# Products and final sums of the fourth branch, and scaled norm tiles, held in PSUM instead of SBUF

## The diff under test

The product of the fourth branch goes into two banks of `mb` (pairs alternate between banks 0, 1 and 2, 3), the final sum is written over it there, and ScalarE and VectorE make the high and low parts from that copy. VectorE waits for the low parts of the pair that held the banks before. In every norm of this kind but one (`n == 2`) the scaled tiles go to banks of `mb` in turn: two banks for the first two norms, three for the others, with a wait of VectorE until the low part of the tile that held the bank is made. Bank 0 holds the broadcast scale factors. `n == 2` keeps the SBUF ring.

```diff
+        def operand_ring(n, ring):
+            if n == 2:
+                return lambda k, part: ring[:, k % 4, part]
+            banks = {0: (1, 3), 1: (1, 2)}.get(n, (1, 2, 3))
+            return lambda k, part: mb[:, banks[k % len(banks)], part]
...
-                    nc.scalar.copy(xh[:, k, home(n, T)], ring[:, k % 4, 0:T]).then_inc(s_xh, 1)
+                    nc.scalar.copy(xh[:, k, home(n, T)], tile(k, slice(0, T))).then_inc(s_xh, 1)
...
+                    free = 2 if n in (0, 1) else 3
+                    if n != 2 and k >= free:
+                        dve.wait_ge(s_xl, op0[n] + k - free + 1)
...
-                        ins = nc.vector.scalar_tensor_tensor(ring[:, k % 4, part], x[:, k, part], gain(k, i),
+                        ins = nc.vector.scalar_tensor_tensor(tile(k, part), x[:, k, part], gain(k, i),
                                                              mb[:, 0, part], ALU.mult, ALU.mult)
...
-                        src, hi, lo = ring[:, (k - 1) % 4, part], xh[...].bitcast(F32), xl[...]
+                        src, hi, lo = tile(k - 1, part), xh[...].bitcast(F32), xl[...]
...
-                    nc.scalar.mul((brh if k < 4 else xh)[...], mix[:, k, 0:T], 0.5).then_inc(s_mh, 1)
+                    nc.scalar.mul((brh if k < 4 else xh)[...], mixed_pair(l, k // 2)[:, k % 2, :], 0.5)\
+                        .then_inc(s_mh, 1)
...
+        def mixed_pair(l, pair):
+            return mb[:, 2 * (pair % 2):2 * (pair % 2) + 2, 0:layer_T(l)]
...
-                    v.scalar_tensor_tensor(lo[...], mix[:, k, 0:T], 0.5, hi[...].bitcast(F32),
+                    v.scalar_tensor_tensor(lo[...], mixed_pair(l, k // 2)[:, k % 2, :], 0.5,
+                                           hi[...].bitcast(F32),
                                            ALU.mult, ALU.subtract)\
                         .then_inc(s_ml, 1)
...
+                        if b == 3 and pair > 1:
+                            dve.wait_ge(s_ml, 8 * l + 2 * (pair - 1))
...
-                        prod = dst if b == 0 else two(pr2, s_, T)
+                        prod = dst if b == 0 else mixed_pair(l, pair) if b == 3 else two(pr2, s_, T)
...
                         if b == 3:
-                            v.tensor_tensor(dst, dst, prod, ALU.add).then_inc(s_mx, 1)
+                            v.tensor_tensor(prod, dst, prod, ALU.add).then_inc(s_mx, 1)
```

More of the change, by code:

```diff
@@ L1117, in parts @@
             return [slice(0, SEQ)] if T == SEQ else [slice(0, SEQ), slice(SEQ, SEQ + CTX)]
+        def operand_ring(n, ring):
[3 more added lines that the diff above has]
+            return lambda k, part: mb[:, banks[k % len(banks)], part]
         def operand_act(act, n, ring, shift=None, between=None):
             _, T, _ = NORMS[n]
+            tile = operand_ring(n, ring)
             for k in range(KD):
@@ L1130, in operand_act @@
                         dst = xh[:, k, home(n, T) if T == SEQ else part]
-                        ins = nc.scalar.activation(dst, ring[:, k % 4, part], ACT.Identity,
+                        ins = nc.scalar.activation(dst, tile(k, part), ACT.Identity,
                                                    bias=shift(k, i))
@@ L1153, in norm_dve @@
                         here = home(n, T) if T == SEQ else part
-                        src, hi, lo = ring[:, (k - 1) % 4, part], xh[:, k - 1, here].bitcast(F32), xl[:, k - 1, here]
+                        src, hi, lo = tile(k - 1, part), xh[:, k - 1, here].bitcast(F32), xl[:, k - 1, here]
                         if shift is None:
@@ L1832, in mixed_hi @@
                     act.wait_ge(s_mx, 4 * l + k // 2 + 1)
-                    nc.scalar.mul((brh if k < 4 else xh)[:, k, home("layer", T)], mix[:, k, 0:T], 0.5).then_inc(s_mh, 1)
+                    nc.scalar.mul((brh if k < 4 else xh)[:, k, home("layer", T)], mixed_pair(l, k // 2)[:, k % 2, :], 0.5)\
+                        .then_inc(s_mh, 1)
             def before(it, j):
@@ L2148, in mixed_lo @@
                     hi, lo = (brh, brl) if k < 4 else (xh, xl)
-                    v.scalar_tensor_tensor(lo[:, k, home("layer", T)], mix[:, k, 0:T], 0.5, hi[:, k, home("layer", T)].bitcast(F32),
+                    v.scalar_tensor_tensor(lo[:, k, home("layer", T)], mixed_pair(l, k // 2)[:, k % 2, :], 0.5,
+                                           hi[:, k, home("layer", T)].bitcast(F32),
                                            ALU.mult, ALU.subtract)\
```

## What the kernel has to compute

```python
def rms_norm(x, g):
    y = x32 * lax.rsqrt(jnp.mean(x32 * x32, axis=-1, keepdims=True) + EPS)
    return (y * g.astype(jnp.float32)).astype(x.dtype)

def modulate(h, shift, scale):
    return h * (1.0 + scale) + shift
...
    gates = jax.nn.sigmoid(zgate.reshape(b, l, N_BRANCH, D_MODEL))
    ys = jnp.stack([y_four, y_conv, y_gqa, y_diff], axis=2)
    return jnp.sum(gates * ys, axis=2) @ lp["w_out"]
```

## Baseline

| | before |
|---|---|
| time, median of 3 | 2003.64 us (2003.41 to 2009.14) |
| span of the profiled execution | 1998.3 us |
| TensorE matmul busy | 1912.5 us (96%) |
| GpSimd busy | 1108.0 us (55%) |
| VectorE busy | 934.3 us (47%) |
| ScalarE busy | 755.8 us (38%) |

### Profiler output for the unedited kernel

One profiled execution on the slowest core, in us unless ns is written; L12 is line 12 of the kernel. 1 busy time (PEld: TensorE's weight loads), 2 busy tenths in 40 slices (PEclk: granted clock), 3 DMA queues, 4 the chain that ended last, 5 costly groups with the idle time before them and its releaser, 6 DMA issues.

```text
span 1998.3 us, 31484 instructions
## 1 busy us (share of the span) xinstructions
PE 1912.5 (96%) x13077; PEld 1644.2 (82%) x13077; DVE 934.3 (47%) x1688; ACT 755.8 (38%) x1212; POOL 1108.0 (55%) x611
## 2 busy tenths in 40 slices
PE   8989999989999999899999999999999999989997
PEld 5578999878887788687778888888788988979997
DVE  7956641364935774732453111114386846372112
ACT  4343553332325422722323222222446435434443
POOL 6435997563535443343443444444468745757885
PEclk8999999989999999999999999999999999989999
DMA  6866776664122132124333323323634421655653
GB/s 165 239 215 225 256 230 219 239 216 156 62 76 64 33 126 64 32 64 137 127 107 126 95 79 121 104 63 110 209 116 128 159 85 54 204 196 174 189 173 98
DMA packets 289490, 276.60 MB, mean 138 GB/s; under 512 B 19802, under 2 KB 276324, under 8 KB 289092
## 3 DMA queue, kind: packets, MB, share of 16 engines
q1 hardware_dynamic: 286804, 271.42, 43.0%
q10 hardware_dynamic: 2192, 2.77, 0.4%
q0 software_dynamic: 352, 0.40, 0.1%
HBM read 266.70 MB, written 4.19 MB: 136 GB/s over the span
## 4 chain that ended last, share of the span: by engine, by line
PE 86%; DVE 6%; ACT 2%; POOL 2%; issue 2%; DMA 1%; SPq 1%; DVEq 0%; ACTq 0%; POOLq 0%
PE gb L2598 19%; PE gb L2599 18%; PE gb L2600 18%; PE gb L1757 3%; PE gb L1755 3%; PE gb L1756 3%; PE gb L1482 3%; PE gb L1483 3%; PE gb L1484 3%; POOL wl L2585 1%; PE mb L1208 1%; PE mb L667 1%; PE gb L667 1%; PE mb L1275 1%; DMA raw<-in_w_ada 1%
## 5 line engine op out<-in xcount | busy, mean ns | idle before, releaser
L2585 POOL TENSOR_TENSOR wl<-raw,wh 128x1024 fp32r<-128x1024 f32 (+3 forms) x448 | 977.8, 2201 | 797.0 <-ACT wh L819 796.7
L819 ACT CAST wh<-raw 128x1024 fp32r<-128x1024 f32 (+3 forms) x452 | 419.4, 937 | 680.8 <-PE gb L2600 399.7
L2598 PE MATMUL gb<-xh,wh 128*128 128x256 f32 (+1 forms) x1856 | 603.4, 325 | 11.0 <-DVE xl L1158 6.9
L2599 PE MATMUL gb<-xl,wh 128*128 128x256 f32 (+1 forms) x1856 | 599.5, 323 | 0.0
L2600 PE MATMUL gb<-xh,wl 128*128 128x256 f32 (+1 forms) x1856 | 599.4, 323 | 0.0
L2598 PEld LDWEIGHTS gb<-xh,wh 128*128 128x128 f32 x1856 | 351.8, 190 | 47.2 <-issue 14.6
L2600 PEld LDWEIGHTS gb<-xh,wl 128*128 128x128 f32 x1856 | 351.8, 190 | 27.6
L2599 PEld LDWEIGHTS gb<-xl,wh 128*128 128x128 f32 x1856 | 351.9, 190 | 27.2
L1755 PE MATMUL gb<-fhh,wh 128*128 128x512 f32 (+1 forms) x352 | 118.4, 336 | 0.0
L1757 PE MATMUL gb<-fhh,wl 128*128 128x512 f32 (+1 forms) x352 | 117.9, 335 | 0.0
L1756 PE MATMUL gb<-fhl,wh 128*128 128x512 f32 (+1 forms) x352 | 117.9, 335 | 0.0
(11 more groups left out here) (475 smaller groups left out, 3028.7 us busy)
## 6 DMA issues: line engine op xcount, KB each, us to landing
raw<-in_w_in SPq DMA_DIRECT2D x62, 1024.0 KB, 5.4
raw<-in_w_ada SPq DMA_DIRECT2D x48, 1024.0 KB, 5.5
raw<-in_w_ffn SPq DMA_DIRECT2D x44, 1024.0 KB, 5.2
raw<-in_mlp_w SPq DMA_DIRECT2D x32, 1024.0 KB, 5.6
raw<-in_w_ffn SPq DMA_DIRECT2D x16, 768.0 KB, 4.3
raw<-in_w_ffn SPq DMA_DIRECT2D x16, 640.0 KB, 4.1
raw<-in_ssm_w_glu SPq DMA_DIRECT2D x8, 1024.0 KB, 6.9
raw<-in_w_out SPq DMA_DIRECT2D x8, 1024.0 KB, 4.8
```

Source lines behind the costliest of these rows:

```text
L819: nc.scalar.copy(split_half(wh, p, j, h), raw_half(p, it, j, h)).then_inc(hi_ready, 1)
L2585: nc.gpsimd.tensor_tensor(split_half(wl, p, j, h), raw_half(p, it, j, h), split_half(wh, p, j, h).bitcast(F32), ALU.subtract)\
L2598: nc.tensor.matmul(o, H[:, k, :], XH, start=st, stop=False)
L2599: nc.tensor.matmul(o, H[:, k, :], XL, start=False, stop=False)
```

## A guess before measuring

TensorE is busy 96% of the span, so only its waits can be won: 5.4 us for drains in the fourth branch plus 2 us in the norms, 7.4 us off 2003.64, gives about 1996.2 us, range 1991.5 to 2000.5.

## On the chip

The edit saved 0.54% of the run time.

The changed kernel took 1994.32 us (1993.42 to 1995.59, four executions) against 2003.53 us before (2002.61 to 2009.14): a ratio of 0.9946, 95% interval 0.9928 to 0.9964. Timed again beside nine more executions of the kernel before it took 1995.49 us against 2005.30, ratio 0.9950 (0.9936 to 0.9963). So it is 9 to 10 us faster.

What follows compares the result with a forecast made beforehand.

Steps and rivals of the forecast that it cites:

- The forecast took GpSimd for the cause: Mixed sum's low parts (L2149): VectorE operations with only SBUF operands stretched, 0.415 to 2.84 us, median 0.69, by GpSimd's traffic.
- The step that both waits for drains go: Fourth branch, layers 0 and 1: two low parts take 1.4 us with a PSUM operand, so TensorE's drain waits, 5.4 us, go.
- the giving back: After the removed waits: a little may be lost again where TensorE meets the next wait, for weights split by GpSimd; unpriced.
- The step that shorter low parts of norms are worth 2 us: Norms (L1158): stretched low parts are a fifth to a third of TensorE's 6.9 + 2.3 us of waits, so 2 us.
- The step that the time comes to 1996.2 us: Whole kernel: 1996.2 us, range 1991.5 to 2000.5; faster by over 0.3% 0.64, within 0.3% 0.32, slower 0.04.
- the forecast's 7.4 us: Whole kernel: 5.4 us from the fourth branch's drain waits plus 2 us from the norms' low parts, off 2003.64 us.
- The way to a slower kernel: PSUM reads and two-slot waits lengthen norms' first tiles, freed 5.4 us become weight waits: about 2006 us; slower, chance 0.04.
- the 0.1 us that the forecast gave the two slots: Two norms with two PSUM slots: waits hold VectorE perhaps 0.1 us a tile, off TensorE's path after the first tiles.

## Afterwards

### Why the forecast held, and where its sum was off

The changed kernel is 9 to 10 us faster. About 5.7 us of that stand at equal granted clock of TensorE, since VectorE's low parts no longer wait for GpSimd: timed alone and at equal clock, the branch's part gave 3.4 us and the norms' part 2.7. The rest, some 4 us, goes with a higher clock, and why the clock was higher stays open.

**The cause is that VectorE waits for GpSimd when both inputs lie in SBUF.** In the kernel before, GpSimd splits weights through the whole fourth branch. Its timeline and VectorE's in layer 1 (L2585 is the splitting, L2170 adds two SBUF tiles; start us, us):

```profile
1725.82 1.29 POOL L2585 TENSOR_TENSOR wl<-raw,wh 128x512 fp32r<-128x512 f32 x1 [0.24 <-ACT wh L819]
```

```profile
1725.14 0.69 DVE L2166 SCALAR_TENSOR_TENSOR pr<-th,gb 128x512 f32<-128x512 f32 x1 [4.64 <-PE gb L2600]
1725.87 1.79 DVE L2170 TENSOR_TENSOR mix<-mix,pr 128x512 f32<-128x512 f32 x1
```

The addition is issued 0.05 us after GpSimd's operation and ends at 1727.66, 0.55 us after GpSimd's end at 1727.11, though it needs only 0.69 us by itself, as the product with one PSUM operand just ahead of it does. It waited for the other to end. With GpSimd's operations cut short in the fourth branch and the output product behind it, which leaves out most low parts of the weights there, the low parts of the mixed sum, still in SBUF, fell from at most 2.84 us to at most 0.69 us, as short as with a PSUM operand. The Trainium skill's page "SBUF — State Buffer", section "Who interferes with whom", says the same: an instruction of VectorE with two SBUF inputs contends with a GpSimd instruction that reads SBUF, and whichever is issued second blocks until the first is done. The trace agrees, with the 0.55 us above. The forecast took GpSimd for the cause on weaker ground, the spread of 0.415 to 2.84 us, and was right.

**The step that both waits for drains go, worth 5.4 us: the waits went, the gain was smaller, 3.4 us at equal clock.** In the branch the loss was that two stretched low parts stood ahead of the drain of the product. With all tiles left in SBUF, but the drain moved ahead of the low parts, the kernel gained as much (ratio 0.9977) as with the branch's part of the change alone (0.9980), 4 to 5 us each by the medians. TensorE's timeline at the end of layer 0's fourth branch, before:

```profile
987.50 0.39 PE L2600 MATMUL gb<-dqTh,wl 128*128 128x512 f32 x1
991.48 0.47 PE L2598 MATMUL gb<-brh,wh 128*128 128x512 f32 x1 [3.60 <-DVE pr L2166]
```

and after:

```profile
988.32 0.39 PE L2620 MATMUL gb<-dqTh,wl 128*128 128x512 f32 x1
990.33 0.47 PE L2618 MATMUL gb<-brh,wh 128*128 128x512 f32 x1 [1.62 <-POOL wl L2605]
```

From start to start 3.98 us became 2.01, so 2.0 us were won of the 3.6. The row names GpSimd for the 1.62 us that are left, but with GpSimd's operations cut short 1.36 us of them stayed: that is the drain itself, 1.23 us, which begins only when TensorE has ended the product that it drains. The forecast's sum took the whole wait off and left this floor out. In layer 1 two waits became one, before and after:

```profile
1749.79 0.38 PE L2598 MATMUL gb<-dqTh,wh 128*128 128x256 f32 x1 [1.83 <-DVE pr L2166]
1756.90 0.36 PE L2598 MATMUL gb<-brh,wh 128*128 128x256 f32 x1 [2.55 <-POOL wl L2585]
```

```profile
1752.37 0.36 PE L2618 MATMUL gb<-brh,wh 128*128 128x256 f32 x1 [3.76 <-POOL wl L2605]
```

The 1.83 us for the drain went and the wait for weights behind it grew by 1.21 us, so 0.6 us were won. That is the giving back that the forecast named without a price; here the row is right for most of it, as with GpSimd cut short the wait at this place was 1.10 us. In waits the two layers together won 2.6 of the 5.4 us.

**The step that shorter low parts of norms are worth 2 us: about right in size, won in the first norm and hidden behind weights in the last.** The norms' part alone gave a ratio of 0.9989 (0.9973 to 1.0004), an interval that still touches 1; at equal clock it is 2.7 us, as worked out below. In the first norm the first two low parts took 0.91 and 2.20 us and now 0.42 each, and TensorE gets from the first to the tenth matmul of the product behind it in 1.13 us in place of 2.43, so 1.3 us were won. In layer 1's last norm the first low part waits for something else. ScalarE's timeline there, before and after:

```profile
1789.17 1.99 ACT L819 CAST wh<-raw 128x1024 fp32r<-128x1024 f32 x2 [5.62 <-DMA raw<-in_w_ffn]
```

```profile
1786.15 1.99 ACT L819 CAST wh<-raw 128x1024 fp32r<-128x1024 f32 x2 [7.16 <-DMA raw<-in_w_ffn]
```

ScalarE casts two weight tiles ahead of the norm's first high part, and these wait for a DMA. The norm's first scaling came 4.58 us earlier than before the change, the cast only 3.02 us: the transfer was issued 4.46 us earlier too, but took 6.49 us in place of 5.05. GpSimd splits the same tiles behind the cast, and the kernel lets TensorE start the product only when the third half tile is split and the first low part made. The timelines of GpSimd, VectorE and TensorE there, after:

```profile
1787.27 2.34 POOL L2605 TENSOR_TENSOR wl<-raw,wh 128x1024 fp32r<-128x1024 f32 x1 [7.66 <-ACT wh L819]
...
1788.55 0.48 DVE L1170 SCALAR_TENSOR_TENSOR xl<-mb,mod,xh 128x256 fp32r<-128x256 f32 x1 [3.33 <-ACT xh L1139]
...
1789.87 0.35 PE L2618 MATMUL gb<-xh,wh 128*128 128x256 f32 x1 [4.70 <-DVE xl L1170]
```

The last row names a low part, but the first one was done at 1789.03, 0.84 us before the matmul. GpSimd's operation ended at 1789.61, 0.26 us before it, and at the two places above where the row names GpSimd (990.33 and 1752.37) the matmul also starts 0.25 to 0.26 us after GpSimd's end. So this wait, 3.3 us before and 4.7 after, now ends with the weights. Before, GpSimd's operation at this place ended at 1792.63 and the matmul came at 1793.06, 0.43 us behind it instead of 0.26, and TensorE stood 0.17 us more for the second low part: shorter low parts could win only some 0.3 us here. With the branch's part alone the same wait was 4.9 us. What the branch had won is spent here in part, 1.4 us.

**What the sum lacked: the granted clock.** By the medians the parts add up to some 6 us, 4 + 2, where the whole change gave 9 to 10. Over 34 executions of the kernel before, the mean granted clock runs from 0.972 to 0.982 (median 0.976) and the time from 1996.7 to 2010.7 us; a straight line through them gives 1.25 us for each 0.001. The changed kernel had 0.978 to 0.981 in all nine executions (median 0.980). At one clock, 0.979, three executions of before took 1999.42, 2001.18 and 2002.55 us and two of the changed kernel 1994.81 and 1996.19: 5.6 us between the means. Measured against the straight line, the nine executions of the changed kernel lie 5.8 us lower on the mean, the ten of the branch's part alone 3.4, the ten of the norms' part alone 2.7 and the ten with the drain moved ahead 4.1 (each some 0.5 us either way, from the scatter of 1.7 us about the line). So at equal clock the two parts add up to the whole, 6.1 against 5.8. The rest, some 4 us, goes with the clock, and neither part alone raised it: a clock of 0.978 or more had 7 of 34 executions before, 3 of 10 with either part and 9 of 9 with both. The profiles put the difference from the start of layer 1's fourth branch to its last norm. Window 1715 to 1810 us, busy time of TensorE, weight load, VectorE, ScalarE, GpSimd, then the granted clock, DMA share and GB/s, for the kernel before, the branch's part alone, the norms' part alone and the whole change:

```profile
1715.00:1810.00 95.00, 83.09 (x655) 78.70 (x654) 52.52 (x67) 36.55 (x55) 59.15 (x28) 0.91 0.56 186
```

```profile
1715.00:1810.00 95.00, 82.23 (x664) 78.14 (x664) 39.65 (x67) 36.88 (x55) 58.81 (x28) 0.93 0.57 188
```

```profile
1715.00:1810.00 95.00, 81.76 (x658) 78.34 (x660) 50.19 (x67) 35.68 (x54) 59.80 (x29) 0.93 0.57 189
```

```profile
1715.00:1810.00 95.00, 82.52 (x686) 78.72 (x685) 37.58 (x67) 36.79 (x56) 61.18 (x28) 0.96 0.60 198
```

0.91 to 0.96 of 95 us is 4.8 us of work at full clock. The two levels are 1.2 and 2.4 GHz, shares of 0.50 and 1.00; in layer 1's fourth branch the kernel before was granted the lower one behind each of its two waits of 1.83 and 2.55 us, the changed kernel behind its single wait of 3.76 us. The 24 matmuls between the two waits take 4.14 us from the first start to the last, and 2.71 us after the change, where no wait stands ahead of them. With GpSimd cut short, which leaves one wait of 1.10 us there, the granted clock was 1.00 from 1700 to 1795 us. But part of the 4.8 us lies behind a wait that the change leaves as it is, of 2.8 us for the low part of the fourth branch's operand. Window 1715 to 1730 us, before and after:

```profile
1715.00:1730.00 15.00, 12.18 (x91) 11.94 (x90) 4.14 (x6) 5.42 (x10) 8.46 (x6) 0.89 0.80 259
```

```profile
1715.00:1730.00 15.00, 12.19 (x104) 11.95 (x103) 3.05 (x6) 6.64 (x11) 9.19 (x5) 1.00 0.72 243
```

Behind that same wait the six profiles of kernels that do all the work show 0.77 to 1.00. So the clock behind a wait differs from execution to execution, and one or two profiles of each kernel don't show why the changed kernel's was higher in all nine; that stays open.

**The step that the time comes to 1996.2 us, in a range of 1991.5 to 2000.5: right, in part by luck.** The measured 1994.32 us lies 1.9 us from it because two misses offset each other: in place of the forecast's 7.4 us there were about 5.7 at equal clock, and some 4 by the clock, which the forecast did not name. The way to a slower kernel, in which PSUM reads and two-slot waits lengthen the norms' first tiles, did not come: ScalarE's reads got shorter, and the 16 low parts of the norms with two PSUM slots take 416 to 425 ns each. In the first norm a tile follows the last after 0.85 us, 0.72 before where nothing was stretched, near the 0.1 us that the forecast gave the two slots, and TensorE does not wait for it.

### What to carry to other kernels

Where GpSimd works beside VectorE, look at the spread of VectorE's two-input operations: if the same line goes from its shortest duration to that of a GpSimd operation and more, give it one operand in PSUM, or put first what another engine waits for; in the branch either gave about the same, 4 to 5 us by the medians. Price a removed wait by what ends next in the same place, the drain's own duration, the next weights or a DMA, and not by its full length; and look up in the kernel what a wait is for, as the row names only what came last by the profile. Where execution times scatter with the granted clock, compare at equal clock as well as by medians.

### What the runs showed of the hardware that was not expected

ScalarE reads PSUM a little faster than SBUF: the cast of 128x256 took 373 ns (406 from SBUF) and the shifted copy 473 ns (508 from SBUF before, 498 from SBUF in the changed kernel, by the medians). VectorE's scaling with one input in SBUF, one in PSUM and its gain taken from SBUF was never stretched: 464 to 482 ns in all 72 cases before, also while GpSimd worked (at 182.64 and 1792.84 us, 0.47 each). And a low part that has waited for one GpSimd operation delays the next in turn: in layer 0's fourth branch the splitting of a 128x1024 half tile took 2.39 to 2.41 us, and 2.81 and 2.82 us right behind such low parts.
